# A two-layer mixer and feed-forward kernel: weight mask moved, last unit's second matmul reordered, compressed outputs in two halves

### Which function is being tuned?

```python
def sgu_group(u, v, ln_g, ln_b, w_s, b_s):          # gated unit
    ...
    mask = jnp.tril(jnp.ones((SGU_CHUNK, SGU_CHUNK), dtype=bool))
    w = jnp.where(mask[None], w_s, 0)
    mixed = jnp.einsum('hts,bcshd->bcthd', w, v) + jnp.transpose(b_s)[None, None, :, :, None]
    return u * mixed.reshape(bsz, s, c)

def nsa_group(...):                                 # attention, compressed branch
    ...
    p_cmp = jax.nn.softmax(jnp.where(cmp_mask, s_cmp, NEG_INF), axis=-1) * cmp_mask
    o_cmp = jnp.einsum('bhtn,bnd->bthd', p_cmp.astype(v_cmp.dtype), v_cmp)
    ...
    imp = jnp.einsum('bhtn,nj->btj', p_cmp, overlap)
    ...

# per layer, x is [8, 2048, 1024], the hidden width 4096
    x = x + rms_norm(jnp.einsum('bse,ed->bsd', mix, w_out[l]), post_mix_norm[l])
    h = rms_norm(x, pre_ffn_norm[l])
    f = jnp.square(jax.nn.relu(jnp.einsum('bsd,df->bsf', h, ffn_w1[l])))
    x = x + rms_norm(jnp.einsum('bsf,fd->bsd', f, ffn_w2[l]), post_ffn_norm[l])
```

### Which lines change?

Three edits. The mask of the gated unit's weights (`affine_select` on `sguwT`) no longer follows their load in GpSimd's queue, but stands in the plan at the first convolution of the layer's first unit. In the last unit, the second feed-forward matmul runs its first nine weight blocks as before, and then each token tile takes the seven remaining blocks before the next tile begins. The compressed outputs are scaled out of PSUM two heads at a time: the convolution waits for the first two heads, the statistics for the other two.

```diff
+        def second(v):
+
+            if v < NU - 1:
+                return [divmod(n, 4) for n in range(64)]
+            return [divmod(n, 4) for n in range(36)] + [(j, ti) for ti in range(4) for j in range(9, 16)]
...
                 dma(out=sgub, in_=P["sgu_b"][l:l + 1]).then_inc(*wpk_in.inc(l))
+
+            def mask_gating(l):
                 q.wait_ge(*wpk_in.at(l))
                 G_.affine_select(out=sguwT[:], in_=sguwT[:], pattern=[[0, 4], [1, 128]], compare_op=ALU.is_ge,
                                  fill=0.0, base=0, channel_multiplier=-1).then_inc(*pool_sguw.inc(l))
...
+                    if g == 0:
+                        todo.append(("sguw", u // NG, mt(u, "conv", 0, 1)))
...
+                        elif what == "sguw":
+                            mask_gating(k)
...
                     for ch in range(2):
                         yield mt(u, "conv", ch)
-                        q.wait_ge(*dve_imp.at(u, "out"))
+                        q.wait_ge(*dve_imp.at(u, "out", 0))
...
+                    q.wait_ge(*dve_imp.at(u, "out", 2))
                     for k in range(2):
                         yield mt(u, "stat", k)
...
-                    for n in range(64):
-                        yield ft(v, "w2", n)
-                        j, ti = divmod(n, 4)
+                    for place, (j, ti) in enumerate(second(v)):
+                        yield ft(v, "w2", place)
+                        n = 4 * j + ti
...
-                    if g:
-                        step(V.tensor_tensor(itmp[:], ov[:, :, :, 65:97], cden[:, 1].unsqueeze(3).to_broadcast([128, 4, 4, 32]), op=ALU.mult))
-                    after()
                     if u:
                         q.wait_ge(*act_nsab.at(u - 1))
-                    V.tensor_tensor(oacc[:].rearrange("p t (h d) -> p h t d", h=4), ov[:, :, :, 0:64], cden[:, 2].unsqueeze(3).to_broadcast([128, 4, 4, 64]), op=ALU.mult).then_inc(*dve_imp.inc(u, "out"))
+
+                    for hs in (slice(0, 2), slice(2, 4)):
+                        if g:
+                            step(V.tensor_tensor(itmp[:, hs], ov[:, hs, :, 65:97], cden[:, 1, hs].unsqueeze(3).to_broadcast([128, 2, 4, 32]), op=ALU.mult))
+                        after()
+                        V.tensor_tensor(oacc[:].rearrange("p t (h d) -> p h t d", h=4)[:, hs], ov[:, hs, :, 0:64],
+                                        cden[:, 2, hs].unsqueeze(3).to_broadcast([128, 2, 4, 64]), op=ALU.mult).then_inc(*dve_imp.inc(u, "out", hs.start))
```

### Where does the old version spend its time?

How to read it: one execution, slowest core, us unless ns; L and a number is a source line. 1 busy time by engine, 2 the same in 40 slices (tenths; PEclk the granted TensorE clock), 3 DMA queues, 4 the chain that set the end, 5 groups by cost and what they waited for, 6 DMA issues and landing times.

```text
span 1832.0 us, 31749 instructions; the slowest of 8 cores (1810.6 to 1832.0 us)
## 1 busy us (share of the span) xinstructions
PE 1617.5 (88%) x10391; PEld 786.5 (43%) x10576; DVE 808.7 (44%) x1615; ACT 831.0 (45%) x1685; POOL 453.3 (25%) x825
## 2 busy tenths in 40 slices
PE   4576989989999988998989989898989988899996
PEld 2233434444444434543434534444444443454343
DVE  4445462456514574145454456345651456403522
ACT  3244345453554446544344444544355443564311
POOL 2430432132401423013241143113240141300110
PEclk9758999999999999999999999999999999999998
DMA  9933977699668897579957997779956899546993
GB/s 180 186 77 89 206 128 173 135 189 201 133 125 156 175 202 161 97 148 218 191 92 184 171 220 125 183 138 192 200 117 138 152 172 218 100 79 131 205 170 91
DMA packets 89711, 286.20 MB, mean 156 GB/s; under 512 B 14000, under 2 KB 18864, under 8 KB 89552
## 3 DMA queue, kind: packets, MB, share of 16 engines
q0 software_dynamic: 58928, 193.16, 64.0%
q1 hardware_dynamic: 30048, 90.95, 14.8%
q10 hardware_dynamic: 576, 0.06, 0.0%
HBM read 430.42 MB, written 33.55 MB: 253 GB/s over the span
## 4 chain that ended last, share of the span: by engine, by line
PE 69%; DVE 8%; issue 7%; DMA 7%; ACT 6%; POOL 3%; DVEq 0%; ACTq 0%; POOLq 0%; SPq 0%
PE ps L947 20%; PE ps L932 20%; PE ps L906 6%; PE ps L695 4%; PE ps L851 3%; PE ps L715 3%; PE ps L871 3%; PE ps L849 2%; DMA wm<-w_feat 2%; PE ps L794 2%; ACT PT L1100 2%; DMA kwin<-sgu_b 2%; DMA wm<-cmp_w 1%; PE ps L853 1%; DVE RG L1515 1%
## 5 line engine op out<-in xcount | busy, mean ns | idle before, releaser
L932 PE MATMUL ps<-hT,ws 128*128 128x512 bf16 x1979 | 474.7, 388 | 11.4 <-issue 4.6
L947 PE MATMUL ps<-ws,fT 128*128 128x512 bf16 x1960 | 480.1, 380 | 4.3
L655 POOL DMA_DIRECT2D ws<-ffn_w x256 | 139.3, 545 | 984.7 <-PE ps L947 563.1
L1100 ACT ACTIVATE PT<-ps 128x512 bf16<-128x512 f32 (+3 forms) x544 | 253.8, 494 | 205.6 <-PE ps L871 164.8
L1582 DVE TENSOR_TENSOR fT<-yb 128x512 bf16<-128x512 f32 x256 | 188.3, 744 | 286.6 <-ACT yb L1142 285.7
L932 PEld LDWEIGHTS ps<-hT,ws 128*128 128x128 bf16 x2048 | 194.4, 100 | 243.0 <-issue 37.3
L947 PEld LDWEIGHTS ps<-ws,fT 128*128 128x128 bf16 x2048 | 187.5, 98 | 191.6 <-issue 1.1
L1142 ACT ACTIVATE yb<-ps 128x512 f32<-128x512 f32 x256 | 152.5, 597 | 256.9 <-PE ps L932 248.9
L871 PE MATMUL ps<-vaug,PT 128*128 128x65 bf16 x1648 | 139.7, 196 | 22.7 <-DVE RG L1515 22.3
L871 PEld LDWEIGHTS ps<-vaug,PT 128*128 128x128 bf16 x1648 | 103.9, 99 | 63.4 <-issue 28.2
L715 PE MATMUL ps<-hT,wm 128*128 128x512 bf16 x489 | 118.6, 388 | 11.7 <-DMA wm<-w_feat 8.0
(11 more groups left out here) (229 smaller groups left out, 1922.9 us busy)
## 6 DMA issues: line engine op xcount, KB each, us to landing
ws<-ffn_w POOLq DMA_DIRECT2D x256, 512.0 KB, 9.1
xm<-x SPq DMA_DIRECT2D x32, 512.0 KB, 9.0
wm<-w_out POOLq DMA_DIRECT2D x32, 512.0 KB, 18.1
x_d<-xm SPq DMA_DIRECT2D x32, 512.0 KB, 6.8
xf<-x_d SPq DMA_DIRECT2D x32, 512.0 KB, 16.4
xm<-x_d SPq DMA_DIRECT2D x32, 512.0 KB, 14.8
wm<-w_feat POOLq DMA_DIRECT2D x28, 512.0 KB, 10.8
x_d<-xf SPq DMA_DIRECT2D x16, 512.0 KB, 9.9
```

What stands on the lines that cost most here:

```text
L655: dma(out=ws[:, n % NWS, :], in_=src).then_inc(*ws_in[n % NWS].inc(v, k))
L932: t = T.matmul(ps[:, 4 + n % 4, :], lhsT=w, rhs=hT2[:, c, :], start=(c == 0), stop=(c == 7))
L947: t = T.matmul(ps[:, 4 + ti, :], lhsT=fT[:, s8 * 4 + c, ti * 128:(ti + 1) * 128], rhs=ws[:, slot, c * 512:(c + 1) * 512], start=(s8 == 0 a ...
L1100: A.activation(out=PT[:, N % NPT, 0:ncol], in_=ps[:, n % 2, 0:ncol], func=AF.Exp, scale=SCALE).then_inc(*act_p.inc(N))
```

### What were the times without the change?

| what | before |
|---|---|
| median time of 3 runs | 1833.49 us (1833.05 to 1834.94) |
| profiled execution's own time | 1833.12 us |
| span of its slowest core (core 4; all cores 1810.6 to 1832.0) | 1832.0 us |
| PE busy (TensorE) | 1617.5 us, 88% |
| DVE busy (VectorE) | 808.7 us, 44% |
| ACT busy (ScalarE) | 831.0 us, 45% |
| POOL busy (GpSimd) | 453.3 us, 25% |
| PE share of the chain that ended last | 69% |
| DMA share of that chain | 7% |
| four matmuls of the second feed-forward product, in that chain | 0.86 us |

### Faster or slower?

The edit saved 0.79% of the run time.

| what | before | after |
|---|---|---|
| median of 20 runs each | 1834.89 us | 1818.97 us |
| ratio to the kernel before, 95% interval | 1 | 0.9921 (0.9892 to 0.995) |
| profiled execution's own time | 1833.12 us | 1810.2 us |
| span of its slowest core | 1832.0 us | 1809.1 us |

The ratio says 14.5 us less (0.0079 x 1834.89; the interval runs from 9.2 to 19.8 us). In six of the changed kernel's 17 fast runs some cores had a lower mean granted clock (0.943 to 0.950, against 0.958 or more) and the time was 1826 to 1837 us; the other eleven have a median of 1815.1 us, so the ratio may understate the change by some 4 us.

What follows compares the result with a forecast made beforehand. TensorE was taken to set the pace through most of the kernel, with waiting cut at three places: 3.5 + 3 + 6.6 = 13 us less, giving 1820.5 us, between 1813 and 1827.

Steps and rivals of the forecast that it cites:

- The split: Compressed outputs: releasing after half the multiplication saves about 0.6 us a unit; 3 us counted, some lost again at the statistics.
- The last matmul: Kernel's end: tile by tile, VectorE's finishing hides under matmul steps; 9.15 us less a stall near 2.5 us, net 6.6 us.
- three whole finishing steps: Kernel's end: three of VectorE's four last tiles, 3.05 us apart, hide under the matmul; 9.15 us leave the path.
- The stall that was set against it: Kernel's end: last weight block wanted 5.2 us after its buffer frees, loads took 8.4 us; near 2.5 us lost.
- The mask: Kernel's start: output weights and copies issued ten to twenty us earlier; only idle transfer time counted, about 3.5 us.
- the hold: Kernel's start: GpSimd's queue waits for the last small weights, 29.22 us on the chain up to 53.5 us.
- The earlier start: First convolution: if the hold itself were the cost, it could start near 74 us, 7 us sooner.
- The way to the other side: First unit's other transfers delayed, seven last loads each late, tail loses over 10 us: 1838 us; slower given 0.02.

### Why the prediction came out where it did

The changed kernel takes 0.9921 of the time before, 14.5 us less; 13 us were forecast, and the measured median, 1818.97 us, lies within the forecast range of 1813 to 1827 us. The main cause is that TensorE waits less for the compressed outputs, which are released two heads at a time. With this edit alone, called the split here, the kernel gained 7.5 us (ratio 0.9959, 0.9938 to 0.9979), and when the convolution was made to wait for all four heads again, the gain was gone (1.0016). The reordered last matmul alone gained 5.0 us (0.9973), the moved mask alone 4.0 us (0.9978); the intervals of the three overlap, so their order is not certain by the times. By the traces it is the same: some 5.9 us of waiting and half clock for the split, 3.8 us for the last matmul, and 3.2 us for the mask, as told below. The three add up to 16.5 us, within the interval of the whole, 9.2 to 19.8 us. The forecast total was near partly by luck, because two of its terms missed in opposite directions.

- **The split: 3 us forecast, 7.5 us measured. The mechanism was right, the term was too small.** The forecast took 0.6 us a unit, added a little for the importance scores, and let part be lost again at the statistics, the matmuls that follow the convolution. The traces show 0.85 to 1.16 us in five of the seven later units, since half of the importance multiplication (0.68 us whole, 0.42 us a half) leaves the wait too; TensorE's idle time ahead of the convolution fell from 10.8 to 6.0 us in the seven units. Nothing was seen to be lost at the statistics. About 1.1 us more were saved in the first 32 matmuls behind these waits (mean of the cores, seven units): on one core the last unit's wait of 3.76 us had been followed by 32 matmuls in 3.54 us, mostly at half clock, and one of 2.60 us was followed by the same 32 in 1.91 us. The remaining 1.6 us of the 7.5 lie within the interval and were not assigned.

- **The last matmul: 6.6 us forecast, 5.0 us measured alone; the gross term was wrong.** The forecast let three whole finishing steps of 3.05 us on VectorE leave the end, 9.15 us. But VectorE's first tile had been under way while TensorE still worked on the other three (three steps of 0.86 us, 2.6 us): from the last matmul to the end the time fell from 14.16 to 7.54 us, 6.6 us. The stall that was set against it, near 2.5 us (the two figures beside it, 8.4 us for a load and 5.2 us of room, differ by 3.2 us), was about right in size, though half clock was not among its causes: the last product grew from 55.42 to 58.2 us (median of the cores), made of waits of 0.8 to 2.8 us for the last weight blocks and, on three cores, some 1.7 us at half clock behind them. With the switch to tile by tile two blocks later the product took 55.42 us on all cores again, which shows that the landing of the blocks was the cause, not the order itself. So some 3.8 us of the changed kernel's gain are from its end.

- **The mask: 3.5 us forecast, 4.0 us measured, 1.8 to 6.1 us; the mechanism held, and the time with it.** The forecast counted only the idle time of the transfers. A kernel that kept the hold on GpSimd but issued the output weights ahead of it gained as much (0.9982 against 0.9978), and its first convolution started at 74.9 against 74.4 us. There the copies were issued 14 us later than with the mask moved, and still landed within 0.7 us of it (75.6 against 74.9 us): the transfers set their time, not the issue. The earlier start that the forecast named and set aside, a convolution near 74 us, did occur in the first unit (74.4 us against 79.3, medians of the cores), though not by way of the hold: on five of eight cores the copies came in time, and the compressed outputs became the next thing that the convolution waited for. But of the 5.5 us that the first unit was early, 3.2 us were left at the last unit, and 4.0 us in the time. Where the rest went is open; the stretches at half clock fall differently in every execution, and one profile for each kernel does not settle it.

- **The way to the other side did not come.** The forecast had named a way to a longer time, by which the first unit's transfers are delayed and seven last loads each arrive late. Only the last one or two weight blocks were late, by 0.8 to 2.8 us in all. In the first unit the copies still held up TensorE on three of eight cores, for 2.9 to 5.3 us, but before it was all eight, for 4.8 to 9.6 us.

### What carries over to other kernels?

An engine that reads several banks for one consumer should release them bank by bank in the order in which the consumer writes them; here one operation cut in two, and a wait moved to its first half, was worth 0.4% (0.2 to 0.6%). When a serial finish on another engine follows a tiled matmul, count what already overlaps before crediting the reordering, and check that each buffer's last load has its landing time between release and use: switching two blocks later took the stall to zero. A queue that waits for a landing also keeps the transfers behind it from being issued, so look for idle DMA slices next to such a wait.

### What did the runs show of the hardware?

A wait of TensorE cost more than its length, which had not been in the forecast. After idle stretches of 2.27 to 2.79 us at the end of the changed kernel, three cores ran at a granted clock of 0.50 (1.2 of 2.4 GHz) for about eight matmuls, 427 ns apart in place of 216 ns; a wait of 2.43 us on another core was followed by none of it. So the same wait cost 1.6 to 1.7 us more or not, from core to core. The Trainium skill, "TensorE: Matmul & The Clock Gate", Part 1 on the clock gate, gives the same two levels, and 426.7 and 215.7 ns between starts of 512-column matmuls; the traces here agree, with 427 and 216 ns. Longer waits were followed by the half clock more often: ahead of the last unit's convolution, after 3.7 to 3.9 us, on 37 of 40 cores of five kernels (18.1 us or more from the convolution's start to the statistics, in place of 16.85 us), and after 2.6 to 2.7 us on 12 of 24 cores of three kernels.
